# Five value products moved from the projection of layer 1 into the combination of layer 0, and unread products in TensorE's waits

## What was changed

The five "ia" items of layer 1 are computed in the combination of layer 0: after the transposes of tile t+1, TensorE takes the eight 128x256 products of tile t into banks 5 to 7 of PSUM; ScalarE copies the five results to `va` at the start of layer 1's projection block. In the same combination 16 products of 128x512, which nobody reads, are issued ahead of the first transpose. Unread products are also issued in routing: three ahead of the wait for `s_cnt` in both layers, and in layer 1 five ahead of the wait for `s_hot` and three behind the last product of the block.

```diff
+        def values_ahead(t):
+            return PS[:, 5, 0:AW] if t == NT - 1 else PS[:, 6 + t // 2, AW * (t % 2):AW * (t % 2) + AW]
...
-            items = ([("ia", t) for t in range(NT)] + [(kind, t) for t in range(NT) for kind in ("glob", "win")]
+            items = (([("ia", t) for t in range(NT)] if layer == 0 else []) + [(kind, t) for t in range(NT) for kind in ("glob", "win")]
                      + [("rest", t) for t in range(NT)])
...
                         if m == 0:
                             pe.wait_ge(s_cte, 1)
+                        if m == 1 and layer > 0:
+                            pe.wait_ge(s_vie, 1)
...
                     act.activation(kT[:, 1, TOK:KEYS], PS[:, 4, P:2 * P], ACT.Copy).then_inc(s_cte, 1)
+                    if layer > 0:
+                        act.wait_ge(s_via, NT)
+                        for t in range(NT):
+                            last = act.activation(va[:, t, :], values_ahead(t), ACT.Copy)
+                        last.then_inc(s_vie, 1)
...
+                    def keep_busy(n):
+                        for _ in range(n):
+                            pe.matmul(PS[:, 2, :], ident, cst[:, 0:512], start=True, stop=True)
+
...
                     if layer + 1 < DEPTH:
                         mod_turn(pe, 0, 4, modrow_next, layer + 1)
+                    keep_busy(3)
                     pe.wait_ge(s_cnt, 1)
                     pe.matmul(PS[:, 7, 0:nte], before, top2, start=True, stop=True)
                     pe.matmul(PS[:, 7, nte:2 * nte], all_ones, top2, start=True, stop=True).then_inc(s_rl, 1)
...
                         next_mod_rows(pe, 3, 0)
+                    else:
+                        keep_busy(5)
                     pe.wait_ge(s_hot, 1)
...
                     last.then_inc(s_slw, 1)
+                    if layer + 1 == DEPTH:
+                        keep_busy(3)
...
+                    def next_values(t):
+                        pe.wait_ge(s_eva, t + 1)
+                        pe.wait_ge(s_ev, t + 1)
+                        if t == 0:
+                            pe.wait_ge(s_win[B_QI], 16)
+                        for k in range(KC):
+                            ins = pe.matmul(values_ahead(t), hT[:, k, col(t)], wblk[:, B_QI, k, AW:2 * AW],
+                                            start=(k == 0), stop=(k == KC - 1), skip_group_check=True)
+                        ins.then_inc(s_via, 1)
+
...
                     if layer + 1 < DEPTH:
+                        for _ in range(16):
+                            pe.matmul(PS[:, 4, :], ident, cst[:, 0:512], start=True, stop=True)
                         for t in range(NT):
...
                             ins.then_inc(s_tr, 1)
+                            if t >= 1:
+                                next_values(t - 1)
+                        next_values(NT - 1)
```

More of the change, by code:

```diff
@@ L373, in clear @@
                 pool.sem_clear(layer_sems[n])
+        def values_ahead(t):
+            return PS[:, 5, 0:AW] if t == NT - 1 else PS[:, 6 + t // 2, AW * (t % 2):AW * (t % 2) + AW]
         for layer in range(DEPTH):
+            s_via = lsem("values_ahead")
             s_mv, s_w0, s_w1, s_w2, s_w3, s_w4 = (
@@ L546, in program @@
                                   "qk_vec", "qk_mean", "qk_rstd", "rotated", "z_turned", "turned_evac", "cache_turned", "cache_evac", "ctx_stored", "ctx_v_stored"))
-            s_hf = lsem("gates_multiplied")
+            s_hf, s_vie = lsem("gates_multiplied"), lsem("values_ahead_evac")
             if layer == 0:
```

## The computation

```python
def trunk_layer(x, cond, ...):
    h = rms_norm(x, norm1_g) * (1.0 + sc1) + sh1
    qa, ia, fza, fzb, ga, qg, kg, vg, qw, kw, vw = split_proj(h @ w_in)   # ia: 256 columns, the values of group A
    ...
    x = x + g1 * (jnp.concatenate([o_a, o_g, o_w], axis=-1) @ w_out)
    h = rms_norm(x, norm2_g) * (1.0 + sc2) + sh2
    x = x + g2 * moe(h, router_w, router_b, w_gate_up, w_down)            # top-2 of 16 experts
    return x, new
```

## Baseline

| | us |
|---|---|
| median of 3 runs | 1489.27 (1488.67 to 1490.45) |
| the profiled execution | 1491.03, span 1489.2 |
| TensorE busy (PE) | 1298.7, 87% of the span |
| VectorE busy (DVE) | 633.4, 43% |
| ScalarE busy (ACT) | 348.3, 23% |
| GpSimd busy (POOL) | 218.9, 15% |

### Its profile

How to read it: one execution, slowest core, us unless ns; L and a number is a source line. 1 busy time by engine, 2 the same in 40 slices (tenths; PEclk the granted TensorE clock), 3 DMA queues, 4 the chain that set the end, 5 groups by cost and what they waited for, 6 DMA issues and landing times. The chain is left out here.

```text
span 1489.2 us, 18948 instructions
## 1 busy us (share of the span) xinstructions
PE 1298.7 (87%) x6682; PEld 781.2 (52%) x6683; DVE 633.4 (43%) x1312; ACT 348.3 (23%) x807; POOL 218.9 (15%) x197
## 2 busy tenths in 40 slices
PE   2999997799999899999659999779999966999980
PEld 1557754477744454544335776446775434454440
DVE  0111643677633523333351146257764343333335
ACT  3210002345511211111141000234552110111111
POOL 0000122531000011101020003064101001111004
PEclk9899999999999889999859999989999986999995
DMA  9610003547262689999452000353603224899945
GB/s 357 234 31 4 0 4 135 174 148 217 115 251 85 253 289 349 368 356 379 159 221 73 2 3 4 113 173 123 163 5 122 72 84 160 325 373 362 370 172 225
DMA packets 114570, 262.66 MB, mean 176 GB/s; under 512 B 10280, under 2 KB 19008, under 8 KB 114496
## 3 DMA queue, kind: packets, MB, share of 16 engines
q1 hardware_dynamic: 100816, 211.85, 40.4%
q0 software_dynamic: 8064, 29.36, 5.2%
q10 hardware_dynamic: 5616, 20.45, 3.4%
HBM read 230.38 MB, written 34.41 MB: 178 GB/s over the span
## 5 line engine op out<-in xcount | busy, mean ns | idle before, releaser
L1890 PE MATMUL PS<-W,T 128*128 128x512 f32 x544 | 243.2, 601 | 4.5 <-ACT T L1943 4.5
L1890 PEld LDWEIGHTS PS<-W,T 128*128 128x128 f32 x544 | 104.7, 193 | 136.1 <-issue 130.3
L667 PE MATMUL PS<-W,hT 128*128 128x384 f32 x320 | 129.8, 487 | 0.0
L1908 PE MATMUL PS<-W,T 128*128 128x512 f32 x272 | 125.9, 607 | 1.3 <-ACT T L1967 1.3
L2014 DVE TENSOR_TENSOR T<-PS,T 128x256 f32<-128x256 f32 x34 | 14.4, 425 | 217.4 <-ACT T L1954 217.4
L1522 PE MATMUL PS<-W 128*128 128x512 f32 x240 | 106.5, 594 | 0.0
L634 PE MATMUL PS<-hT,W 128*128 128x512 f32 x192 | 101.1, 609 | 0.0
L1450 POOL DMA_INDIRECT T<-h_rows,T x36 | 42.1, 1171 | 367.9 <-PE PS L1880 315.3
L1954 ACT ACTIVATE T<-PS 128x256 f32<-128x256 f32 x34 | 13.0, 383 | 312.2 <-PE PS L1890 312.2
L670 PEld LDWEIGHTS PS<-W,hT 128*128 128x128 f32 x320 | 60.9, 190 | 42.3
L1908 PEld LDWEIGHTS PS<-W,T 128*128 128x128 f32 x272 | 50.2, 195 | 52.7 <-issue 52.7
(11 more groups left out here) (287 smaller groups left out, 1989.2 us busy)
## 6 DMA issues: line engine op xcount, KB each, us to landing
W<-in_w_gate_up SPq DMA_DIRECT2D x34, 2048.0 KB, 12.9
W<-in_mod_w SPq DMA_DIRECT2D x19, 2048.0 KB, 8.2
W<-in_w_down SPq DMA_DIRECT2D x34, 1024.0 KB, 10.7
y_rows<-T ACTq DMA_DIRECT2D x34, 512.0 KB, 8.8
W<-in_w_in SPq DMA_DIRECT2D x8, 2048.0 KB, 14.9
T<-gate_lines SPq DMA_DIRECT2D x16, 512.0 KB, 7.1
y_rows<-cst SPq DMA_DIRECT2D x1, 7680.0 KB, 33.4
T<-in_mod_w SPq DMA_DIRECT2D x3, 2048.0 KB, 13.8
```

Of the source, the lines that this page charges most:

```text
L667: pe.matmul(out[:, 0:QW].rearrange("p (j v d) -> p j v d", v=KVH, j=G), lhsT, w[:, 0:QW].rearrange("p (v j d) -> p j v d", v=KVH, j=G), st ...
L1890: last = pe.matmul(PS[:, 2 + par, :], hgT[:, par, k, :], w[:, k, :], start=(k == 0), stop=(k == KC - 1))
L1908: last = pe.matmul(PS[:, 6 + b, :], haT[:, par, col(f)], w[:, f, col(b, 512)], start=(f == 0), stop=(f == 1))
```

## Timing with the edit

The kernel needs nearly the same time, 0.28% less.

The changed kernel takes 1487.68 us (median) against 1489.96 us for the kernel before; the ratio is 0.9972 (95% interval 0.9959 to 0.9985), so it is faster by 0.28%, about 4 us. 11 us had been forecast. The ratio is not the quotient of the two medians, which differ by 2.3 us here: it weighs all 16 executions of either kernel, and their means differ by 4.2 us. Run again, beside further executions of the kernel before, it took 1485.46 us against 1491.04 us, ratio 0.9960 (0.9944 to 0.9976). Single executions of it lie between 1479.89 and 1489.02 us, those of the kernel before between 1487.56 and 1494.33 us.

The account below looks back on a forecast made before the run. TensorE was taken to set the pace in the projection, but to wait in the combination and follow VectorE's chain in routing. Gains of 6.8 us (values) and some 4 us (routing) sum to 11 us: 1478.5 us, range 1473.5 to 1483.5.

Parts of the forecast that it names:

- Values partly hidden in the combination, 6.8 us: Layer 1's projection loses 17.4 us of values and 2.2 us of low clock but starts 12.8 us later: net gain 6.8 us.
- the projection starts 12.8 us later: Layer 1's projection starts at about 783.7 instead of 770.9, after values, transposes, low clock and barrier in the combination.
- TensorE's idle time at the barrier at 1.85 us: Between combination and layer 1's projection: a barrier of 1.85 us added after 782, giving a start at about 783.7.
- 2 us for the low clock: In the combination from 759.4: 2 us added for the low clock, with full clock expected about 4.5 us later.
- The sixteen unread products delay nothing and leave the first transposes at the low clock: Combination: 14 us of unread products fit inside 20.15 us idle; some 6 us idleness follows, transposes at 755.5 still low clock.
- Routing gains 4 us: Routing of both layers: unread products gain some 4 us together, from layer 1's products, first expert tile and layer 0's wait.
- half of the 4.1 us of the slots and weights products: Layer 1's routing: about half of 4.1 us returns on products taking 4.46 and 4.47 us, as 2 to 3 us gaps stay.
- The three products behind the last one: Layer 1's routing: add 2.6 us ahead of the barrier; first expert tile (9.43 against 7.0 us) returns slightly more, net 1.
- In layer 0 1.2 us was to be gained: Layer 0's routing: about 1.2 us gained from a shorter wait.

## Review

### Why the forecast was near in the combination and wrong in the sum

**Main cause of what was measured.** Moving the value columns gains, and the unread products of routing, which were to gain 4 us more, take part of it back: by the times about 8 us and 3 us. The unread products ended too early, ran at the low clock themselves, or moved the low clock onto work that counts. With the values ahead and no unread product the kernel took 1481.43 us against 1491.16 (ratio 0.9944, 0.9924 to 0.9965). With routing's unread products alone it took 1494.86 us against 1491.16 (ratio 1.0022, 1.0010 to 1.0035). Both together, the change, gave ratios of 0.9972 and 0.9960 in two measurements. The size of the first part is uncertain: the two traces differ by 5.9 us in the stretches behind the first 416 to 419 us, and by 3.2 us in that first stretch, which no edit touches. In the trace of the changed kernel the two stages that the values move between gain 8.9 us, the attention loses 2.1 us, and routing and expert tiles lose 4.7 us. The forecast was a gain of 11 us, 1478.5 us with a range from 1473.5 to 1483.5; the measured 1487.68 us lies above it.

**Values partly hidden in the combination, 6.8 us: the mechanism was right, the size too low.** The prediction said that 17.4 us leave a projection that TensorE fills, and 2.2 us of low clock at its start with them, and that the projection starts 12.8 us later because the values only partly fit into the waits. In the trace it starts 10.15 us later after the last expert product (45.66 us against 35.51), and reaches its first "glob" product (the first product behind the old place of the values) 19.1 us sooner after that. Net: 8.9 us. The prediction kept TensorE's idle time at the barrier at 1.85 us, where the changed kernel shows 0.33 us: ScalarE and VectorE have finished `hT` before the last value products, so TensorE arrives last. It also charged 2 us for the low clock, where the first tile of values took 4.22 us against 3.62 us for the next, 0.6 us more.

**The sixteen unread products delay nothing and leave the first transposes at the low clock: right.** They end 6.6 us ahead of the first transposes, which take 1.97 us with them as without them. The kernel without them reaches the projection in 45.38 us against 45.66.

**Routing gains 4 us: the step that failed.** It had three parts.
- In layer 1 half of the 4.1 us of the slots and weights products was to come back. Nothing did: 4.46 us each, as before. Five unread products at the full clock end 3.95 us ahead of the wait's end, and the clock is low again (0.50) from the start of the slots products. With nine of them, so that the gap was 0.53 us, the slots products took 2.41 us. The weights products still took 4.30 us, even with two more unread products filling the gap ahead of them: the clock fell just behind the twenty small slots products, although TensorE was busy throughout by the profile. Whether the small products brought it down is not shown.
- The three products behind the last one were to cost 2.6 us and give back that and 1 us more. They ran at the low clock, where they took 5.47 us in the changed kernel; they put the first expert tile off by 4.6 us there, and the tiles took 3.1 us less. In the kernel that had only these three it was 4.5 us and 1.7 us. That kernel took 1492.96 us against 1491.97 (ratio 1.0012, 1.0000 to 1.0024). The price of 2.6 us was one for the full clock, although the products stand directly behind a group that the prediction itself read at the low one.
- In layer 0 1.2 us was to be gained. At most 0.9 us was there: in the kernel before the slots products start 0.9 us after VectorE's tables are done. In the changed kernel the modulation products ran at the full clock and this 0.9 us did go; but the low stretch moved onto the slots products (3.79 us instead of 2.41), the transposes behind them and the first expert tile: +1.3 us up to the end of the weights products and +1.9 us in the expert tiles, net of the 0.9 us. The prediction had put the moved low clock at nothing. With these three products alone the kernel took 1492.37 us against 1491.04 (ratio 1.0006, 0.9995 to 1.0016): the loss (20.4 to 20.5 us and 207.6 to 207.8 us for the two stretches) stands in five of the six profiled executions with these three products, and in none of the four without them (19.1 to 19.7 and 205.9 to 206.1 us), but the times do not show that it is there in all executions.

**A term that was missing: 2.1 us in layer 1's attention.** Every kernel with the shorter projection took 222.3 us there instead of 220.25. The work is the same; the low clock takes 16.8 us of the first 40 instead of 10.4. With forty unread products standing where the values had been, the stretch took 218.82 us, with a mean clock of 0.87 in its first 40 us. So the move of the values as such costs nothing there; what costs is the shorter projection ahead, and with it the way that the clock falls in the sparse stretch behind. Why it falls for longer is not shown. The prediction had put this term at nothing. By luck it cancels the other error of the same part: 8.9 us less 2.1 us is the 6.8 us that was forecast.

**How far the clock can be planned.** Short windows inside one level read 0.50 or 1.00 here, and other values only where the clock changes. The Trainium skill, "TensorE: Matmul & The Clock Gate", Part 1, names two states of the clock gate, 1.2 and 2.4 GHz; the traces agree, with the shares 0.50 and 1.00. One and the same kernel, the one with the values alone, ran at 1479 to 1482 us with a mean clock of 0.945 and at 1486 us with 0.939. The same section of the Trainium skill says that the number of slow products at a ramp varies between runs of one kernel; the runs here show such a variation in the mean clock, 0.945 and 0.939. The section puts the cost of the ramp under 1% of a typical kernel's span and advises against fitting a specific count; the change here, 0.28%, is smaller than that bound.

**What stays open.** The kernel without the last three products measured 1481.43 us (ratio 0.9936, 0.9917 to 0.9955), 5 us better by the ratios than the change's first measurement and 4 us better than its second. Of the 7.2 us between the two spans its trace accounts for 1.1 us in layer 1, for 2.4 us in layer 0 (19.62 and 206.15 us against 20.42 and 207.76) and for 3.5 us ahead of layer 0's first output projection, where the two kernels are the same (414.73 against 418.25 us). Why layer 0 came out better there, with the same three products in it, was not settled. That first stretch differs by 2.4 us between two executions of the changed kernel, so chance can be a large part.

### What to carry to other kernels

Move real work into TensorE's waits when the stage that it leaves is filled by TensorE, and price it by the difference of the two stages: here one stage became 19.1 us shorter and the other 10.2 us longer. Then look at the stage behind as well: it became 2.1 us longer. Unread products shortened the products behind them in routing in one place only, where the gap up to them was 0.53 us (2.41 us instead of 4.46); with 3.95 us of idle time between, nothing came back, and behind the next two, without a gap, the last group took 4.30 us instead of 4.46. So count the idle time behind them, price them at the clock that rules where they start, and do not expect them to pay ahead of a barrier: here three of them put the next stage off by 4.5 us and gave back 1.7 us. A higher mean granted clock or a busier TensorE is no evidence of a faster kernel: the kernel with the values alone had a mean clock of 0.945 and took 1481 us, the changed one 0.953 and took 1488 us.

### What the runs showed of the hardware that was not expected

- The clock fell while TensorE was busy without a gap by the profile: with nine unread products ahead, granted clock 1.00 from 1232 to 1234 and 0.53 from 1234 to 1236, behind twenty products of 25 columns that had taken 2.41 us. The next twenty took 4.30 us. What brought the clock down there no run separates.
- Shortening a dense stretch from 144.2 us to 125.1 us (projection start to first "rest" item) lengthened the low clock in the sparse stretch behind it from 10.4 to 16.8 us, in all five kernels that did it, whatever the distance of the sparse stretch from the start of the program (939.1 to 945.1 us).
- From its third tile on the expert loop runs at 11.39 to 11.40 us for a tile in every kernel. In layer 0 only the first tile (11.5 to 12.6 us) and the last (14.1 us, or 14.8 to 14.9 us) differ from kernel to kernel.
